# Feed-forward activations of a hybrid decoder trunk transposed by VectorE in 32x32 blocks

## The chip, the cores and the metric

The program runs on one core of a Trainium2 chip. The metric is the device time of one execution in microseconds (us), as the median over the runs. Engines are named as the profile names them: PE is TensorE (matmuls, and transposes as matmuls against an identity), PEld its weight loads, DVE is VectorE, ACT is ScalarE, POOL is GpSimd, SP is the queue that starts most DMAs.

## What is computed

Two layers, 256 tokens, 1024 channels, float32. Each layer is a token mixer (latent attention, a convolution module, a pooling mixer, merged by gates) and a feed-forward part. The change is in the feed-forward part alone:

```python
def ffn_sublayer(x, norm_pre, w_gate, w_up, w_down, norm_post):
    h = rms_norm(x, norm_pre)
    y = (jax.nn.silu(h @ w_gate) * (h @ w_up)) @ w_down
    return rms_norm(y, norm_post)
```

`w_gate` and `w_up` are 1024x2816, `w_down` is 2816x1024. The hidden activations `silu(...) * (...)` leave PE with the tokens on the partitions, and the product with `w_down` needs them with the 2816 hidden channels on the partitions: 22 tiles of 128 channels by 256 tokens. That transposition is what the change concerns.

## The kernel before

**Precision by splitting.** Every float32 product is made of three fp32r products: high part by high part, high by low, low by high (`mm3`, L395 to L399). So each weight and each activation has a high part (ACT rounds it, `hi`, `hi_T`) and a low part (DVE subtracts, `lo`, `lo_T`).

**The weight stream.** The weights come as 135 units per layer of 128x1024 floats (fewer columns in a few), through a ring of five slots (`RING = 5`). For unit u of the stream, SP loads `raw` into slot u % 5 when the low part of unit u-5 is done (`load`, L349); ACT makes the high part when the load has landed and PE has used unit u-5 (`hi`, L821, semaphore `unit_used`); DVE makes the low part after that (`lo`, L1144); PE uses the unit when the low part is done (`unit_ready`). One full unit is twelve matmuls with 512 columns on PE: two tiles of 128 tokens (t = 0, 1), twice three products each. So ACT's work for a unit can begin when PE has used the fifth unit before it, four units ahead of PE's need.

**The feed-forward part.** The unit numbers are those within the layer. Units 69 to 108 are five chunks F0 to F4 of 512 hidden channels each: four units of `w_gate` into the PSUM banks 0 and 1 of `acc`, then four of `w_up` into banks 2 and 3. Units 109 to 112 are the last chunk FL of 256 channels, with gate and up side by side in banks 0 and 1. Units 113 to 134 are `w_down` (`wide_group`, use "DOWN"), which accumulates in all four banks: its first two units are done for t = 1 (banks 2 and 3) and then for t = 0 (banks 0 and 1), and all later ones for t = 0 first.

When the gate half of a chunk is complete, ACT writes `silu` of it to `sg`. When the up half is complete, DVE multiplies (`hidden`, L1448 and L1452, for FL L1473) and writes the result to `hid`, which is the buffer `u_sb`; this frees the PSUM banks (semaphores `free`). PE transposes `hid` of chunk j-1 between the gate and the up half of chunk j, eight 128x128 blocks, into the two PSUM banks `tp` (`hid_transposes`, L786; names H0 to H9, and HL0, HL1 for FL with four blocks). ACT copies `tp` to `hT_hi` (`hi_T`), DVE writes `hT_lo` (`lo_T`).

PE can't begin DOWN for t = 0 before both tiles of FL's `hidden` have freed banks 0 and 1:

```python
                    def one(i, t, second):
                        if i == 0:
                            bank_free(2 * t, use)
                            bank_free(2 * t + 1, use)
```

**What sets the order.** Every engine works through its own list in the order in which the program is written, and waits only on semaphores. No scheduler moves anything. In the DVE's list the low halves of the units (`los`), `lo_T` and `hidden` stand in one fixed row.

Of the kernel before, what the change touches and what calls it, by code (L numbers as in the profile page):

```python
# [9 lines left out]
ALU = mybir.AluOpType  # L10
# [31 lines left out]
LAST_W = D_FF - 512 * FULL_CHUNKS  # L42

# [37 lines left out]
def fulls(pair, use):  # L81
# [7 lines left out]
       "M0", "M1", "M2", "M3", "F0", "F1", "F2", "F3"] + [f"H{i}" for i in range(10)] + ["HL0", "HL1"])  # L89
# [54 lines left out]
def build(nc, W, pool_w, par_d, const_d, gain_d, x_d, xc_d, pos_d, out_d):  # L144
    with ExitStack() as ctx:
# [3 lines left out]
        def sem(name):  # L149
            return ctx.enter_context(nc.semaphore(name))  # L150
# [58 lines left out]

        cq = gates[:, :, D:D + Q_RANK + CKV_W]  # L210
# [43 lines left out]
        last_silu = sem("last_silu")  # L254
        half_sq = sem("half_sq")
# [59 lines left out]
        def tp_emptied(eng, l, n):  # L315

            eng.wait_ge(tp_free[n % 2], l * (T_USES // 2) + n // 2 + 1)

# [75 lines left out]
        def _(pe):  # L394
# [23 lines left out]
            for l in range(LAYERS):  # L418
# [367 lines left out]
                def hid_transposes(name, chunk, tiles, bank):  # L786

                    for t in range(TOK):
                        acc_freed(pe, l, bank + t, chunk)
                        transposes(TPN[name] + t, [(hid[:, t, c * P:(c + 1) * P], P) for c in range(tiles)])  # L790

                for j in range(1, FULL_CHUNKS):
                    col_group(U_FFN + 8 * j, 4, 2, 512, 0, f"F{j}", XT)
                    hid_transposes(f"H{2 * (j - 1)}", f"F{j - 1}", 4, 2)
                    col_group(U_FFN + 8 * j + 4, 4, 2, 512, 1, f"F{j}", XT)

                def last_beside(i):
                    if i == 2:
                        hid_transposes("H8", "F4", 4, 2)

                col_group(U_LAST, 4, 2, 2 * LAST_W, 0, "FL", XT, beside=last_beside)

                def down_waits(i, t):
                    if i == 2 and t == 0:
                        hid_transposes("HL0", "FL", 2, 0)
                    if i % 4 == 0:
                        tp_emptied(pe, l, TPN["H0"] + i // 2 + t)
# [6 lines left out]
        def _(act):  # L814
# [3 lines left out]
            for l in range(LAYERS):  # L818
# [252 lines left out]
                entry(U_FFN, "F", R_F, "MIX", l, R_MIX, l * 4 + 2)  # L1071
                his(74, 77)
# [5 lines left out]
                for j in range(1, FULL_CHUNKS):  # L1078
                    his(U_FFN + 8 * j + 4, U_FFN + 8 * j + 8)
                    for t in range(TOK):  # L1080
                        bank(t, f"F{j}")
                        acc_freed(act, l, 2 + t, f"F{j - 1}")
                        act.activation(sg[:, t, :], acc[:, t, :], ACT.Silu, scale=rstd(l, R_F + t)
                                       ).then_inc(free[t], 1)
                    for t in range(TOK):
                        hi_T(f"H{2 * (j - 1) + t}", hT_hi[:, 4 * (j - 1):4 * j, tokens(t)])
                    his(U_FFN + 8 * j + 8, U_FFN + 8 * j + 12)

                his(113, 115)
                for t in range(TOK):  # L1090
                    hi_T(f"H{8 + t}", hT_hi[:, FT - 6:FT - 2, tokens(t)])
                his(115, 117)
# [6 lines left out]
                his(117, 119)  # L1099
                for t in range(TOK):  # L1100
                    hi_T(f"HL{t}", hT_hi[:, FT - 2:FT, tokens(t)])
                his(119, 135)
# [14 lines left out]
        def _(dve):  # L1117
# [23 lines left out]
            for l in range(LAYERS):  # L1141
# [305 lines left out]

                def hidden(t, use):  # L1448
                    bank(2 + t, use)
                    acc_freed(dve, l, t, use)  # L1450
                    stat_ready(dve, l, R_F + t)
                    dve.scalar_tensor_tensor(out=hid[:, t, :], in0=acc[:, 2 + t, :],  # L1452
                                             scalar=rstd(l, R_F + t), in1=sg[:, t, :],
                                             op0=ALU.mult, op1=ALU.mult).then_inc(free[2 + t], 1)

                for t in range(TOK):
                    hidden(t, "F0")
                for j in range(1, FULL_CHUNKS):
                    los(U_FFN + 8 * j + 4, U_FFN + 8 * j + 8)
                    for t in range(TOK):  # L1460
                        k = slice(4 * (j - 1), 4 * j)
                        lo_T(f"H{2 * (j - 1) + t}", hT_lo[:, k, tokens(t)], hT_hi[:, k, tokens(t)])
                    los(U_FFN + 8 * j + 8, U_FFN + 8 * j + 12)
                    for t in range(TOK):
                        hidden(t, f"F{j}")
                los(113, 115)
                for t in range(TOK):
                    lo_T(f"H{8 + t}", hT_lo[:, FT - 6:FT - 2, tokens(t)], hT_hi[:, FT - 6:FT - 2, tokens(t)])
                los(115, 117)
                for t in range(TOK):  # L1470
# [4 lines left out]
                                             op0=ALU.mult, op1=ALU.mult).then_inc(free[t], 1)  # L1475
                los(117, 119)
                for t in range(TOK):
                    lo_T(f"HL{t}", hT_lo[:, FT - 2:FT, tokens(t)], hT_hi[:, FT - 2:FT, tokens(t)])
                los(119, 135)
# [232 lines left out]
```

## Time and profile before

| | us |
|---|---|
| median of 3 runs | 804.0 (803.91 to 804.4) |
| the profiled execution | 804.11 |
| its span in the trace | 802.3 |
| PE busy | 794.7 (99%) |
| DVE busy | 556.8 (69%) |
| ACT busy | 427.5 (53%) |
| POOL busy | 78.7 (10%) |

The profiled execution is 1.8 us longer than its span, which is what lies around the program's own instructions. It is within 0.1 us of the median of the runs. Busy shares are means over the whole program. The engines' roles change from stage to stage, so a share says little about a single stage. The granted TensorE clock is 0.998 of full speed over the span.

### The profile page before, as it was taken

The page shows a single profiled execution, that of the slowest core. Times are in us where ns is not written, and L with a number is a line of the kernel's source. Part 1 is how long each engine was busy: PE and PEld are TensorE (multiplying, and loading weights), DVE is VectorE, ACT ScalarE, POOL GpSimd, SP SyncE. Part 2 cuts the span into 40 slices and gives each one's busy share as a digit, 9 for nine tenths or more (in the row PEclk, how much of TensorE's full clock was granted, in tenths as well). Part 3 has the DMA queues.
Part 4 walks back from the last instruction along what each step waited for, and adds up shares of the span by engine and source line. Part 5 has one row for each costly group of instructions (what it writes and reads, how often), then busy time and mean ns, then how long its engine had stood idle before and what let it go on. Part 6 is the DMA issues. An engine that isn't in the chain of part 4 may idle for free.

```text
span 802.3 us, 10124 instructions
## 1 busy us (share of the span) xinstructions
PE 794.7 (99%) x3828; PEld 671.7 (84%) x3828; DVE 556.8 (69%) x790; ACT 427.5 (53%) x604; POOL 78.7 (10%) x111
## 2 busy tenths in 40 slices
PE   9999999999999999999999999999999999999997
PEld 7998888888888888888889888888888888888885
DVE  6689999789674555554476979996877655555443
ACT  6587555554554444444475666565536544445431
POOL 1620000122300000000221100002304000000000
PEclk9999999999999999999999999999999999999999
DMA  9675444445575556555355644444563755555531
GB/s 358 220 251 172 146 153 152 157 153 189 178 245 192 184 177 203 168 197 188 129 199 191 214 158 145 144 158 157 167 226 132 259 186 185 183 183 165 205 129 52
DMA packets 41487, 145.47 MB, mean 181 GB/s; under 512 B 4656, under 2 KB 4656, under 8 KB 41440
## 3 DMA queue, kind: packets, MB, share of 16 engines
q1 hardware_dynamic: 41040, 143.15, 52.9%
q0 software_dynamic: 256, 1.16, 0.4%
q8 instruction: 30, 0.49, 0.2%
q10 hardware_dynamic: 144, 0.52, 0.2%
q14 instruction: 17, 0.14, 0.1%
HBM read 143.77 MB, written 1.05 MB: 181 GB/s over the span
## 4 chain that ended last, share of the span: by engine, by line
PE 98%; DMA 1%; ACT 0%; DVE 0%; DVEq 0%; POOLq 0%; issue 0%; SPq 0%; POOL 0%; ACTq 0%
PE acc L397 28%; PE acc L399 27%; PE acc L398 27%; PE acc L516 7%; PE tp L471 4%; PE misc L678 1%; PE tp L696 1%; PE tp L483 1%; DMA gates<-x_cols 1%; PE misc L638 0%; PE tp L654 0%; PE misc L397 0%; PE misc L399 0%; PE misc L398 0%; PE misc L640 0%; ACT w_hi L830 0%
## 5 line engine op out<-in xcount | busy, mean ns | idle before, releaser
L1156 DVE TENSOR_TENSOR w_lo<-raw,w_hi 128x1024 fp32r<-128x1024 f32 (+2 forms) x246 | 300.6, 1229 | 153.4 <-ACT w_hi L830 151.7
L830 ACT ACTIVATE w_hi<-raw 128x1024 fp32r<-128x1024 f32 (+2 forms) x252 | 259.8, 1041 | 197.5 <-PE acc L399 191.3
L397 PE MATMUL acc<-w_hi,xT_hi 128*128 128x512 f32 (+2 forms) x692 | 269.2, 389 | 0.0
L399 PE MATMUL acc<-w_hi,xT_lo 128*128 128x512 f32 (+2 forms) x692 | 265.2, 383 | 0.0
L398 PE MATMUL acc<-w_lo,xT_hi 128*128 128x512 f32 (+2 forms) x692 | 265.0, 383 | 0.0
L399 PEld LDWEIGHTS acc<-w_hi,xT_lo 128*128 128x128 f32 x692 | 129.9, 188 | 24.8
L398 PEld LDWEIGHTS acc<-w_lo,xT_hi 128*128 128x128 f32 x692 | 130.1, 188 | 23.5
L397 PEld LDWEIGHTS acc<-w_hi,xT_hi 128*128 128x128 f32 x692 | 130.1, 188 | 23.4
L397 PE MATMUL acc<-w_hi,hT_hi 128*128 128x512 f32 (+1 forms) x300 | 117.6, 392 | 0.0
L399 PE MATMUL acc<-w_hi,hT_lo 128*128 128x512 f32 (+1 forms) x300 | 116.3, 388 | 0.0
L398 PE MATMUL acc<-w_lo,hT_hi 128*128 128x512 f32 (+1 forms) x300 | 116.2, 387 | 0.0
L1231 DVE SCALAR_TENSOR_TENSOR cacc<-hcT,par,cacc 128x256 f32<-128x256 f32 x240 | 101.3, 480 | 0.0
L399 PEld LDWEIGHTS acc<-w_hi,hT_lo 128*128 128x128 f32 x300 | 56.3, 188 | 11.3
L398 PEld LDWEIGHTS acc<-w_lo,hT_hi 128*128 128x128 f32 x300 | 56.4, 188 | 10.9
L397 PEld LDWEIGHTS acc<-w_hi,hT_hi 128*128 128x128 f32 x300 | 56.4, 188 | 10.9
L1525 POOL TENSOR_SCALAR mean<-ssq 128x1 f32<-128x1 f32 x23 | 8.8, 384 | 453.1 <-ACT qk L849 452.6
L1184 DVE TENSOR_TENSOR hT_lo<-tp,hT_hi 128x512 fp32r<-128x512 f32 (+2 forms) x40 | 23.3, 619 | 19.5 <-ACT hT_hi L864 19.5
L864 ACT ACTIVATE hT_hi<-tp 128x512 fp32r<-128x512 f32 (+2 forms) x40 | 19.7, 542 | 18.6 <-PE tp L471 18.6
L1152 DVE SCALAR_TENSOR_TENSOR w_lo<-raw,par,w_hi 128x512 fp32r<-128x512 f32 (+1 forms) x30 | 25.0, 865 | 6.4 <-ACT w_hi L830 6.4
L1132 DVE TENSOR_TENSOR acc<-acc,gain 128x512 f32<-128x512 f32 x16 | 10.4, 692 | 25.6 <-ACT qk L849 22.6
L1017 ACT ACTIVATE qk<-tp 128x256 f32<-128x256 f32 (+1 forms) x16 | 7.9, 491 | 36.2 <-PE tp L471 36.2
L516 PE MATMUL acc<-w_hi,xT_hi 128*128 128x512 f32 x76 | 24.0, 396 | 0.8 <-ACT w_hi L830 0.8
(146 smaller groups left out, 631.9 us busy)
## 6 DMA issues: line engine op xcount, KB each, us to landing
raw<-weights SPq DMA_DIRECT2D x247, 512.0 KB, 3.4
raw<-weights SPq DMA_DIRECT2D x14, 384.0 KB, 3.5
raw<-weights SPq DMA_DIRECT2D x8, 288.0 KB, 3.9
gain<-gains SPq DMA_DIRECT2D x4, 512.0 KB, 6.8
x_sb<-x_rows SPq DMA_DIRECT2D x2, 512.0 KB, 9.4
out_rows<-x_sb SPq DMA_DIRECT2D x4, 256.0 KB, 2.1
const<-consts POOLq DMA_DIRECT2D x1, 896.0 KB, 7.9
gates<-x_cols SPq DMA_DIRECT2D x3, 256.0 KB, 7.5
```

The lines of the kernel that those rows point to most:

```text
L397: pe.matmul(out, a_hi, b_hi, start=start, stop=False)
L398: pe.matmul(out, a_hi, b_lo, start=False, stop=False)
L399: return pe.matmul(out, a_lo, b_hi, start=False, stop=stop)
L471: mm = pe.transpose(tp[0:rows, b, i * P:(i + 1) * P], src, ident)
L516: mm = pe.matmul(b, src[:, kt, tokens(t)], w[:, s, 512 * j:512 * (j + 1)], start=kt == 0 and src is xT_hi and w is w_hi, stop=last and kt ...
L830: ins = act.activation(w_hi[:, s, first:end], raw[:, s, first:end], ACT.Copy, scale=by)
L864: act.activation(dst, split3(tp[0:dst.shape[0], n % 2, 0:w], dst.shape[1]), ACT.Copy, scale=by).then_inc(tp_hi, 1)
L1132: dve.tensor_tensor(acc[:, 2 * t + h, :], acc[:, 2 * t + h, :], gain[:, k], ALU.mult).then_inc(yg_done, 1)
L1152: ins = dve.scalar_tensor_tensor(out=w_lo[:, s, first:end], in0=raw[:, s, first:end], scalar=par[:, l, col:col + 1], in1=f(w_hi[:, s, firs ...
L1156: ins = dve.tensor_tensor(w_lo[:, s, 0:width], raw[:, s, 0:width], f(w_hi[:, s, 0:width]), ALU.subtract)
L1184: dve.tensor_tensor(dst, split3(src, a), f(src_hi), ALU.subtract).then_inc(tp_free[n % 2], 1)
L1231: ins = dve.scalar_tensor_tensor(out=cacc[:, c, :], in0=src, scalar=w, in1=cacc[:, c, :], op0=ALU.mult, op1=ALU.add)
```

## The change

PE's transposes of the hidden activations are removed (44 of them in a layer), with the uses H0 to HL1 of the `tp` banks. In their place DVE transposes. One DVE instruction transposes blocks of 32x32 within 32 partitions, for up to four tiles of channels at a time (32 partitions by 128 elements, by 64 for FL), from partitions 32q of `hid` to partitions 32c of a buffer `placed`, which lies in a part of `gates` that is unused at that time. Sixteen of them (q and c from 0 to 3) turn one tile of 128 tokens of one chunk: `turn(j, b, t)`. ACT then makes `hT_hi` from `placed` (`hi_hidden`), and DVE `hT_lo` from `placed` and `hT_hi` (`lo_hidden`). Both undo the order of the blocks by their access patterns. Three semaphores are new: `turn_done`, `hid_hi` and `hid_lo`. PE waits in DOWN on `hid_lo` where it waited on `tp_free`.

```diff
+        placed = gates[:, 1, 0:D].rearrange("p (q t k j) -> p q t k j", q=QUADS, t=TOK, k=4)
...
                 for j in range(1, FULL_CHUNKS):
                     col_group(U_FFN + 8 * j, 4, 2, 512, 0, f"F{j}", XT)
-                    hid_transposes(f"H{2 * (j - 1)}", f"F{j - 1}", 4, 2)
                     col_group(U_FFN + 8 * j + 4, 4, 2, 512, 1, f"F{j}", XT)
...
+                def hi_hidden(j):
+
+                    for t in range(TOK):
+                        act.wait_ge(turn_done, TOK * (l * CHUNKS + j) + t + 1)
+                        act.activation(hid_part(hT_hi, j, t), placed_for(j, t), ACT.Copy).then_inc(hid_hi, 1)
...
+                def turn(j, b, t):
+
+                    k = hid_tiles(j).stop - 4 * j
+                    if l or j:
+                        dve.wait_ge(hid_lo, TOK * (l * CHUNKS + j - 1) + t + 1)
+                    dve.wait_ge(free[b + t], l * FREED[b // 2] + freed(b // 2, f"F{j}" if j < 5 else "FL") + 1)
+                    src = hid[:, t, 0:k * P].rearrange("p (k q j) -> p k q j", k=k, q=QUADS)
+                    for q in range(QUADS):
+                        for c in range(QUADS):
+                            ins = dve.transpose(placed[BLK * c:BLK * (c + 1), q, t, 0:k, :],
+                                                src[BLK * q:BLK * (q + 1), :, c, :])
+                    ins.then_inc(turn_done, 1)
...
                 for t in range(TOK):
                     hidden(t, "F0")
+                turn(0, 2, 0)
                 for j in range(1, FULL_CHUNKS):
-                    los(U_FFN + 8 * j + 4, U_FFN + 8 * j + 8)
-                    for t in range(TOK):
-                        k = slice(4 * (j - 1), 4 * j)
-                        lo_T(f"H{2 * (j - 1) + t}", hT_lo[:, k, tokens(t)], hT_hi[:, k, tokens(t)])
+                    los(U_FFN + 8 * j + 4, U_FFN + 8 * j + 6)
+                    turn(j - 1, 2, 1)
+                    los(U_FFN + 8 * j + 6, U_FFN + 8 * j + 8)
+                    lo_hidden(j - 1)
                     los(U_FFN + 8 * j + 8, U_FFN + 8 * j + 12)
                     for t in range(TOK):
                         hidden(t, f"F{j}")
+                    turn(j, 2, 0)
                 los(113, 115)
-                for t in range(TOK):
-                    lo_T(f"H{8 + t}", hT_lo[:, FT - 6:FT - 2, tokens(t)], hT_hi[:, FT - 6:FT - 2, tokens(t)])
+                turn(4, 2, 1)
                 los(115, 117)
+                lo_hidden(4)
                 for t in range(TOK):
                     bank(t, "FL")
```

After FL's `hidden` come `turn(5, 0, 0)`, two low halves, `turn(5, 0, 1)`, five low halves and `lo_hidden(5)`.

DVE's list around chunk F1 of the first layer. `w_lo` are low halves of weights, `u_sb` is written by `hidden`, `hT_lo` by `lo_T` or `lo_hidden`; each row's `x` is a count. Before:

```order
L1156 TENSOR_TENSOR w_lo<-raw,w_hi 128x1024 [waits hi_done] x7
L1452 SCALAR_TENSOR_TENSOR u_sb<-acc,rstd,sg 128x512 [waits r_done,free0,full1]
L1452 SCALAR_TENSOR_TENSOR u_sb<-acc,rstd,sg 128x512 [waits r_done,free1,unit_used]
L1156 TENSOR_TENSOR w_lo<-raw,w_hi 128x1024 [waits hi_done] x4
L1184 TENSOR_TENSOR hT_lo<-tp,hT_hi 128x4x128 [waits tp_hi] x2
L1156 TENSOR_TENSOR w_lo<-raw,w_hi 128x1024 [waits hi_done] x4
```

And now, where `gates` is the buffer `placed`:

```order
L1168 TENSOR_TENSOR w_lo<-raw,w_hi 128x1024 [waits hi_done] x7
L1485 SCALAR_TENSOR_TENSOR u_sb<-acc,rstd,sg 128x512 [waits r_done,free0,full1]
L1485 SCALAR_TENSOR_TENSOR u_sb<-acc,rstd,sg 128x512 [waits r_done,free1,unit_used]
L1469 STREAM_TRANSPOSE gates<-u_sb 32x128 [waits free2]
L1469 STREAM_TRANSPOSE gates<-u_sb 32x128 x15
L1168 TENSOR_TENSOR w_lo<-raw,w_hi 128x1024 [waits hi_done] x2
L1469 STREAM_TRANSPOSE gates<-u_sb 32x128 [waits free3]
L1469 STREAM_TRANSPOSE gates<-u_sb 32x128 x15
L1168 TENSOR_TENSOR w_lo<-raw,w_hi 128x1024 [waits hi_done] x2
L1476 TENSOR_TENSOR hT_lo<-gates,hT_hi 128x4x128 [waits hid_hi] x2
L1168 TENSOR_TENSOR w_lo<-raw,w_hi 128x1024 [waits hi_done] x4
```

The four low halves after `hidden` now stand in pairs behind sixteen transposes each.

DVE's list between the `hidden` of F4 and that of FL, first layer. Before:

```order
L1452 SCALAR_TENSOR_TENSOR u_sb<-acc,rstd,sg 128x512 [waits r_done,free1,unit_used]
L1156 TENSOR_TENSOR w_lo<-raw,w_hi 128x1024 [waits hi_done] x2
L1184 TENSOR_TENSOR hT_lo<-tp,hT_hi 128x4x128 [waits tp_hi] x2
L1156 TENSOR_TENSOR w_lo<-raw,w_hi 128x1024 [waits hi_done] x2
L1473 SCALAR_TENSOR_TENSOR u_sb<-acc,rstd,sg 128x256 [waits last_silu,full0]
L1473 SCALAR_TENSOR_TENSOR u_sb<-acc,rstd,sg 128x256 [waits last_silu,unit_used]
```

And now:

```order
L1485 SCALAR_TENSOR_TENSOR u_sb<-acc,rstd,sg 128x512 [waits free1,r_done,turn_done,unit_used]
L1469 STREAM_TRANSPOSE gates<-u_sb 32x128 [waits free2,hid_lo]
L1469 STREAM_TRANSPOSE gates<-u_sb 32x128 x15
L1168 TENSOR_TENSOR w_lo<-raw,w_hi 128x1024 [waits hi_done] x2
L1469 STREAM_TRANSPOSE gates<-u_sb 32x128 [waits free3,hid_lo]
L1469 STREAM_TRANSPOSE gates<-u_sb 32x128 x15
L1168 TENSOR_TENSOR w_lo<-raw,w_hi 128x1024 [waits hi_done] x2
L1476 TENSOR_TENSOR hT_lo<-gates,hT_hi 128x4x128 [waits hid_hi] x2
L1509 SCALAR_TENSOR_TENSOR u_sb<-acc,rstd,sg 128x256 [waits last_silu,full0,turn_done]
L1509 SCALAR_TENSOR_TENSOR u_sb<-acc,rstd,sg 128x256 [waits last_silu,unit_used]
```

Thirty-two transposes now stand ahead of FL's `hidden`, which frees banks 0 and 1.

## Rows read from the trace of the kernel before

**Rows 1.** The page's parts 1 (busy) and 4 (chain of waits, by engine).

```profile
PE 794.7 (99%) x3828; PEld 671.7 (84%) x3828; DVE 556.8 (69%) x790; ACT 427.5 (53%) x604; POOL 78.7 (10%) x111
...
PE 98%; DMA 1%; ACT 0%; DVE 0%; DVEq 0%; POOLq 0%; issue 0%; SPq 0%; POOL 0%; ACTq 0%
```

**Rows 2.** Timeline, PE, second layer: start us, duration us, engine, line, instruction.

```profile
644.59 1.03 PE L471 MATMUL tp<-const,u_sb 128*128 128x128 f32 x8
645.38 0.48 PE L397 MATMUL acc<-w_hi,xT_hi 128*128 128x512 f32 x1
645.69 0.39 PE L398 MATMUL acc<-w_lo,xT_hi 128*128 128x512 f32 x1
...
649.80 0.39 PE L398 MATMUL acc<-w_lo,xT_hi 128*128 128x512 f32 x1
...
660.90 0.39 PE L399 MATMUL acc<-w_hi,xT_lo 128*128 128x512 f32 x1
...
741.60 0.60 PE L471 MATMUL tp<-const,u_sb 128*128 128x128 f32 x4
741.95 0.47 PE L397 MATMUL acc<-w_hi,hT_hi 128*128 128x512 f32 x1
```

**Rows 3.** The chain that ended last, in order of time: start, us, what.

```profile
644.75 0.87 PE tp L471 x8
667.42 0.87 PE tp L471 x8
```

**Rows 4.** Timeline, DVE, second layer, one chunk; in brackets the idle time before.

```profile
645.99 1.29 DVE L1184 TENSOR_TENSOR hT_lo<-tp,hT_hi 128x512 fp32r<-128x512 f32 x2 [1.56 <-ACT hT_hi L864]
...
655.00 1.23 DVE L1156 TENSOR_TENSOR w_lo<-raw,w_hi 128x1024 fp32r<-128x1024 f32 x1 [1.49 <-ACT w_hi L830]
656.15 1.40 DVE L1452 SCALAR_TENSOR_TENSOR u_sb<-acc,rstd,sg 128x512 f32<-128x512 f32 x2
657.73 1.23 DVE L1156 TENSOR_TENSOR w_lo<-raw,w_hi 128x1024 fp32r<-128x1024 f32 x1 [0.18 <-ACT w_hi L830]
```

**Rows 5.** Timeline, ACT, second layer, the copy of the transposed chunk.

```profile
668.04 1.07 ACT L864 ACTIVATE hT_hi<-tp 128x512 fp32r<-128x512 f32 x2
671.14 1.06 ACT L830 ACTIVATE w_hi<-raw 128x1024 fp32r<-128x1024 f32 x1 [1.07 <-PE acc L399]
```

**Rows 6.** Timeline, DVE, attention stage of the first layer: short instructions.

```profile
99.83 0.43 DVE L1339 TENSOR_TENSOR misc<-misc,const 128x256 f32<-128x256 f32 x1
100.30 0.42 DVE L1342 TENSOR_REDUCE nmx<-misc 128x2 f32<-128x256 f32 x1
...
100.72 0.27 DVE L1356 TENSOR_TENSOR qk<-tp,rinv 128x128 f32<-128x128 f32 x1
100.91 1.21 DVE L1156 TENSOR_TENSOR w_lo<-raw,w_hi 128x1024 fp32r<-128x1024 f32 x1
102.04 1.67 DVE L1231 SCALAR_TENSOR_TENSOR cacc<-hcT,par,cacc 128x256 f32<-128x256 f32 x4
```

**Rows 7.** DVE's groups by form: busy us, mean ns, idle before.

```profile
L1184 DVE TENSOR_TENSOR hT_lo<-tp,hT_hi 128x512 fp32r<-128x512 f32 x28 | 18.2, 686 | 17.6 <-ACT hT_hi L864 17.6
...
L1184 DVE TENSOR_TENSOR hT_lo<-tp,hT_hi 128x256 fp32r<-128x256 f32 x8 | 3.0, 420 | 0.0
...
L1315 DVE TENSOR_SCALAR diag<-const,crstd 128x128 f32<-128x128 f32 x4 | 1.0, 286 | 1.6 <-POOL crstd L1583 1.6
```

**Rows 8.** Timeline, second layer: DVE, `hidden` of F4 and FL.

```profile
724.15 1.40 DVE L1452 SCALAR_TENSOR_TENSOR u_sb<-acc,rstd,sg 128x512 f32<-128x512 f32 x2
...
736.93 0.48 DVE L1473 SCALAR_TENSOR_TENSOR u_sb<-acc,rstd,sg 128x256 f32<-128x256 f32 x1 [0.52 <-ACT sg L1096]
```

**Rows 9.** Timeline, PE, second layer: the first matmul of DOWN for t = 0.

```profile
738.88 0.39 PE L397 MATMUL acc<-w_hi,hT_hi 128*128 128x512 f32 x1
```

**Rows 10.** Windows at the end: us, busy (x) of each engine, PEclk, DMA share, GB/s.

```profile
796.00:797.00 1.00, 0.62 (x3) 0.19 (x1) 0.00 (x0) 0.28 (x1) 0.00 (x0) 1.00 0.00 0
...
798.00:799.00 1.00, 0.00 (x0) 0.00 (x0) 0.73 (x2) 0.00 (x0) 0.37 (x1) 0.94 0.00 0
799.00:800.00 1.00, 0.00 (x0) 0.00 (x0) 0.81 (x2) 0.00 (x0) 0.00 (x0) 0.50 0.00 0
```

## What the change should do to the time

> **What bounds the kernel now.** I read the busy shares and the chain of waits first. PE is busy for 99% of the span and makes 98% of the chain [rows 1], so everything that leaves PE's list is time, unless another engine then comes late. Next come the timelines of PE, DVE and ACT in the feed-forward part of the second layer. PE starts a matmul of 512 columns every 0.2265 us (49 of them from 649.80 to 660.90, [rows 2]), so a unit of twelve is 2.72 us and a chunk of eight units 21.75 us. The chain shows the transposes of successive chunks 22.67 us apart [rows 3]: the difference of 0.92 us is PE's price for eight transposes. In DVE's timeline nearly every low half of a weight comes after 1.5 us of waiting for ACT [rows 4], which itself waits for PE to release a slot. DVE therefore follows PE with some 45% of a chunk to spare, and the ring gives it a lead of four units over PE's need. That spare time is what the change spends.
>
> **What is removed.** Eight transposes delay the next matmul by 0.79 us, and the one behind it comes 0.31 instead of 0.23 us later: 0.87 us, as the chain also says [rows 2, 3]. I take 0.9, between this and 0.92. The four of FL cost 0.35 + 0.09 = 0.44 us [rows 2]. A layer has five blocks of eight and one of four: 4.94 us, two layers 9.9 us. All of it lies on the path. With nothing late the profiled execution's 804.1 us would become 794.2.
>
> **What is added, per instruction.** No row of before has a transpose on DVE, nor an instruction that writes to other partitions than it reads. Call x the time from one such instruction to the next. The rows bound it. An instruction of 128 elements was followed by the next start after 0.19 us (100.72 to 100.91, [rows 6]); there neighbours overlap. The same size takes 0.286 us from start to end on SBUF [rows 7], and where an instruction needs the result of the one before it starts 0.04 us after its end (99.83 + 0.43 to 100.30, [rows 6]): 0.33. A transposed block can't leave before its 32 elements are in, and an element costs 1.04 ns (686 less 420 ns for 256 elements, [rows 7]), which adds up to 0.03: the upper end is 0.36, the lower 0.19. I take 0.31, that is, neighbours that don't overlap and most of the fill, since each of the sixteen goes to another 32 partitions than the one before, unlike the overlapping pairs; its nearest row is the 0.286.
>
> The Trainium skill ("DVE: Perf Modes", section on the three transpose paths) gives 311 ns for a VectorE transpose of 128x128 in bf16, and advises TensorE for a full 128x128 transpose where PSUM will do. By that figure the sum is the one below. No run here shows it yet.
>
> **What is added, per chunk.** DVE's own work in a chunk is eight low halves at 1.14 us (100.91 to 102.04 and 655.00 to 656.15, [rows 4, 6]), two `hidden` (1.33: the pair's 1.40 less the overlap of 0.08) and two parts of the activations (1.21, likewise) [rows 4]: 11.7 us. With 32 transposes it is 11.7 + 32x = 21.6 us at 0.31, against PE's 21.75. It just fits, and the lag that would otherwise grow from chunk to chunk begins at x = 0.314. Inside the chunk the ring has to cover the two bursts. `hidden` ends some 1.1 us after PE has begun the next gate half. The third low half behind it, with both bursts in front, is done at 1.1 + 16x + 2.3 + 16x + 1.2 = 4.6 + 32x = 14.5 us. PE needs it after four loaded units and two more, at 16.3. So PE doesn't wait there, with 1.8 us to spare.
>
> ACT's copy reads SBUF instead of PSUM and stands behind the second burst; the weights' high parts that are queued behind it start at 14 us instead of 12. ACT has 1.07 us of waiting before such a part and more before later ones [rows 5], and DVE reaches them only at 17, so I cost it at nothing. SP's loads wait for the low halves: one done at 14.5 us has its successor landed some 3.5 us later by the page, while the slot is released by PE at 19. That is nothing too, but would cost if DVE came later by 1 us.
>
> **What becomes late: FL.** DVE must run `hidden` of FL before PE may begin DOWN in banks 0 and 1. Before, it ended at 737.41 and PE started there at 738.88 [rows 8, 9], 1.5 us later. FL has four units, not eight, but the change puts both bursts of F4 into it. From the moment when PE begins FL, PE comes to banks 0 and 1 after four units and two halves: 5 x 2.72 = 13.6 us. DVE: 1.1 until `hidden` of F4 is done (725.55 against PE's start at 738.88 - 13.6 - 0.87 = 724.4), a burst, two low halves 2.3, a burst, two low halves 2.3, the activations' low parts 1.2, `hidden` of FL 0.9: 7.8 + 32x = 17.7 us. PE waits 4.1 us in each layer, 8.2 us in all. Only x below 0.18 would hide it, which lies under every bound.
>
> Behind it the two bursts of FL have 64 elements per instruction: x less 64 x 1.04 ns = 0.243, or 3.9 us per burst. Unit 117 is ready 5.0 us after PE goes on and needed at 8.2, unit 119 at 11.2 and needed at 13.6. So nothing more is lost.
>
> **The clock.** At the end of before, PE stops within the window from 796 to 797, and the granted clock is 0.94 from 798 to 799 and 0.50 after it [rows 10], the lower level of 1.2 GHz. It fell about 2.3 us after the last matmul. A wait of 4 us would let it fall in each layer. No row shows how soon it rises again. If it takes as long as the fall, PE does half its work for 2.3 us and loses 1.15 us; twice, 2.3 us. The bounds are 0 and about double, 5 us.
>
> **Sum:** 804.1 - 9.9 + 8.2 + 2.3 = 804.7 us. The profiled execution is 0.1 us over the median, so the same number stands for the median: 804.6. The gain is real and is given back at one place.
>
> **Rivals.**
> *Overlap.* If transposes to different partitions overlap like the 128-element pair, x is 0.19 to 0.24. At 0.20 FL's `hidden` is done at 14.2, PE waits 0.6 us per layer, too short for the clock: 794.2 + 1.2 = 795.4; at 0.24 it is 798. The overlapping row speaks for it. The alternating partitions speak against it.
> The Trainium skill ("DVE: Perf Modes", section on two Vector instructions with no wait between them) says that an instruction whose output starts in another group of 32 partitions than the last output begins only when all earlier ones have finished. By that rule this rival falls; no row of before shows it.
> *VectorE is the bound* (the slower side). From x = 0.314 on, DVE's chunk is longer than PE's, and each of the four further chunks of a layer pushes FL later by 32x - 10.05, on top of 7.8 + 32x - 13.6 at FL. At the upper end of 0.36 that is 4 x 1.5 + 5.7 = 11.6 us per layer: 794.2 + 23.2 + 2.3 = 819.7. At 0.33 it is 810. For it speaks that the margin is only 0.15 us in a chunk; against it that the upper end adds up every surcharge.
> *The clock stays up* or x is 0.28: 794.2 + 6.2 to 8.2 = 800.4 to 802.4. The same mechanism, a small gain.
> *The removed transposes don't pay*, because PE waits for something else at the same places: 804.1 + 8.2 + 2.3 = 814.6. PE's column shows no idle time there, so this is unlikely.
>
> **How the numbers follow.** The forecast, neighbours one after the other with x from 0.28 to 0.32 and a clock that falls, spans 800.4 to 807 and has 0.40. The same with the clock up has 0.12, overlap 0.27, VectorE as the bound 0.18, the last rival 0.03. Faster than 802.5 (0.2% is about what a measurement of this kernel can tell from no change) are overlap, the clock rival and a small piece of the forecast: 0.43. Within 0.2% lies about half of the forecast and a little more: 0.24. Slower is the rest, 0.33. For the range I leave out the fastest tip of overlap and the slow half of VectorE as the bound, 0.15 together: 795 to 816. The forecast's own range is 800 to 807.
>
> **What would show it.** The time from one DVE transpose to the next: near 0.31, with 0.20 for overlap and 0.33 or more for the bound. PE at 99% but for one gap per layer of some 4 us before DOWN's matmuls for t = 0, released by FL's `hidden`, and a granted clock of 0.5 behind it. DVE without idle time from F0 to FL. Chunks of PE 21.75 us apart. Gaps of PE at the third up unit of a chunk would mean the bound; no gap before DOWN would mean that my list of what stands in front of FL's `hidden` is wrong.

## The result, and the profile after

| | before | after |
|---|---|---|
| median of the runs | 804.21 us | 807.2 us (806.27 to 808.52) |
| the profiled execution | 804.11 | 806.27 |
| its span | 802.3 | 804.5 |

The change costs 3.0 us, 0.4% (ratio 1.0039, 95% interval 1.0025 to 1.0054). The time lies in the predicted range, 2.6 us above the forecast and 0.2 above the forecast's own range. The profiled execution is the shortest of five; the trace is read for what it shows, 2.2 us, and the other 0.9 us are taken up where the clock is.

The page of after, its parts 1 and 4, answers to [rows 1]:

```profile
PE 788.0 (98%) x3740; PEld 664.4 (83%) x3740; DVE 660.2 (82%) x1174; ACT 428.1 (53%) x604; POOL 78.6 (10%) x111
...
PE 71%; DVE 24%; issue 3%; DMA 1%; ACT 1%; DVEq 0%; POOLq 0%; SPq 0%; POOL 0%; ACTq 0%
```

PE has 88 instructions and 6.7 us of busy time less (some 10 less for the removed transposes, 3.4 more for slow matmuls, see below), DVE 384 instructions and 103 us more. DVE's 24% of the chain must not be read as its price: the chain is followed back from a moment when PE waited for DVE, and as DVE has no pause from one chunk to the next, it stays on DVE back to `hidden` of F0. What DVE costs PE stands in the view of the waits (engine and line, what it waited for: us in all, times, longest):

```profile
DVE w_lo L1168 <- ACT w_hi L839: 62.1, 53, 2.8
...
PE acc L419 <- DVE u_sb L1509: 8.6, 2, 4.3
```

PE's two waits for DVE's `u_sb` are for FL's `hidden`, one in each layer, the place that the prediction named. DVE's own waiting for ACT's high parts, 151.7 us before, is 62.1: that is the spare time that was spent.

**The gap.** Timeline of PE, first layer, where DOWN goes from its products for t = 1 to those for t = 0, and at the end the same place in the second layer (start, duration, instruction; in brackets the idle time before):

```profile
339.40 0.39 PE L421 MATMUL acc<-w_hi,hT_lo 128*128 128x512 f32 x1
344.13 0.53 PE L419 MATMUL acc<-w_hi,hT_hi 128*128 128x512 f32 x1 [4.34 <-DVE u_sb L1509]
344.45 0.63 PE L420 MATMUL acc<-w_lo,hT_hi 128*128 128x512 f32 x1
...
347.44 0.57 PE L421 MATMUL acc<-w_hi,hT_lo 128*128 128x512 f32 x1
347.85 0.39 PE L419 MATMUL acc<-w_hi,hT_hi 128*128 128x512 f32 x1
348.08 0.39 PE L420 MATMUL acc<-w_lo,hT_hi 128*128 128x512 f32 x1
...
735.15 0.39 PE L421 MATMUL acc<-w_hi,hT_lo 128*128 128x512 f32 x1
739.83 0.47 PE L419 MATMUL acc<-w_hi,hT_hi 128*128 128x512 f32 x1 [4.29 <-DVE u_sb L1509]
```

From start to start 4.73 us pass where 0.23 would do: 4.50 us lost. In the second layer it is 4.68 (735.15 to 739.83), 4.45 lost. Then nine matmuls take 3.72 us (344.13 to 347.85) instead of 2.04, and ten in the second layer 3.95 (739.83 to 743.78) instead of 2.27: 1.7 us lost each time. The windows of the stretch in the first layer say why (us; busy and count of PE, PEld, DVE, ACT, POOL; PEclk; DMA share, GB/s):

```profile
343.00:344.00 1.00, 0.00 (x0) 0.00 (x0) 1.00 (x4) 0.36 (x1) 0.00 (x0) 1.00 1.13 307
344.00:345.00 1.00, 0.87 (x3) 0.75 (x4) 0.95 (x5) 0.00 (x0) 0.00 (x0) 0.70 0.59 233
345.00:346.00 1.00, 1.00 (x4) 0.81 (x3) 0.95 (x5) 0.00 (x0) 0.00 (x0) 0.50 0.46 184
...
347.00:348.00 1.00, 1.00 (x4) 0.81 (x3) 0.93 (x5) 0.95 (x1) 0.00 (x0) 0.59 0.00 0
348.00:349.00 1.00, 1.00 (x6) 0.79 (x5) 1.00 (x1) 0.19 (x1) 0.00 (x0) 1.00 0.00 0
```

The granted clock is still 1.00 while PE stands still. It falls to 0.50, the level of 1.2 GHz, only after PE has gone on, and by the windows it stays there for 3.4 us, in both layers. So of 2.2 us in the profiled execution, 8.95 are the two gaps, 3.4 the slow matmuls behind them, and -10.1 remain for the removed transposes.

**DVE.** Its timeline in the second layer, from `hidden` of F4 to FL:

```profile
721.59 1.40 DVE L1485 SCALAR_TENSOR_TENSOR u_sb<-acc,rstd,sg 128x512 f32<-128x512 f32 x2
722.90 5.04 DVE L1469 STREAM_TRANSPOSE gates<-u_sb 32x128 f32<-32x128 f32 x16
727.98 2.36 DVE L1168 TENSOR_TENSOR w_lo<-raw,w_hi 128x1024 fp32r<-128x1024 f32 x2
730.25 5.05 DVE L1469 STREAM_TRANSPOSE gates<-u_sb 32x128 f32<-32x128 f32 x16
735.33 2.36 DVE L1168 TENSOR_TENSOR w_lo<-raw,w_hi 128x1024 fp32r<-128x1024 f32 x2
737.61 1.29 DVE L1476 TENSOR_TENSOR hT_lo<-gates,hT_hi 128x512 fp32r<-128x512 f32 x2
738.82 0.87 DVE L1509 SCALAR_TENSOR_TENSOR u_sb<-acc,rstd,sg 128x256 f32<-128x256 f32 x2
739.60 3.97 DVE L1469 STREAM_TRANSPOSE gates<-u_sb 32x64 f32<-32x64 f32 x16
743.60 2.36 DVE L1168 TENSOR_TENSOR w_lo<-raw,w_hi 128x1024 fp32r<-128x1024 f32 x2
```

No idle time, and the order is the one that the prediction added up. A burst of sixteen takes 5.08 us (722.90 to 727.98): x = 0.3175 us. With 64 elements it is 4.00 / 16 = 0.25. And one whole chunk, first layer, from `hidden` to the next `hidden`:

```profile
238.76 1.40 DVE L1485 SCALAR_TENSOR_TENSOR u_sb<-acc,rstd,sg 128x512 f32<-128x512 f32 x2
...
260.54 1.40 DVE L1485 SCALAR_TENSOR_TENSOR u_sb<-acc,rstd,sg 128x512 f32<-128x512 f32 x2
```

It is 21.78 us, against 21.75 for PE. PE doesn't wait within the chunks.

### The profile page after: what moved, and what is told of

Read it like the earlier page. It is cut to its first block, busy times and chain, and to the rows that moved or that the text cites. A ratio compares the mean times of both kernels' runs of the same rounds, so it can differ in the third digit from the quotient of the medians.

```text
span 804.5 us, 10348 instructions
## 1 busy us (share of the span) xinstructions
PE 788.0 (98%) x3740; PEld 664.4 (83%) x3740; DVE 660.2 (82%) x1174; ACT 428.1 (53%) x604; POOL 78.6 (10%) x111
## 4 chain that ended last, share of the span: by engine, by line
PE 71%; DVE 24%; issue 3%; DMA 1%; ACT 1%; DVEq 0%; POOLq 0%; SPq 0%; POOL 0%; ACTq 0%
PE acc L419 19%; PE acc L421 19%; PE acc L420 19%; DVE gates L1469 12%; DVE w_lo L1168 9%; PE acc L538 7%; PE tp L493 3%; DVE hT_lo L1476 2%; PE misc L700 1%; PE tp L718 1%; DVE u_sb L1485 1%; PE tp L505 1%; DMA gates<-x_cols 1%; PE misc L660 0%; PE tp L676 0%
## 5 line engine op out<-in xcount | busy, mean ns | idle before, releaser
L1168 DVE TENSOR_TENSOR w_lo<-raw,w_hi 128x1024 fp32r<-128x1024 f32 (+2 forms) x246 | 295.8, 1226 | 63.4 <-ACT w_hi L839 62.1
L1469 DVE STREAM_TRANSPOSE gates<-u_sb 32x128 f32<-32x128 f32 (+1 forms) x384 | 111.8, 291 | 4.9
L538 PE MATMUL acc<-w_lo,xT_hi 128*128 128x512 f32 x76 | 23.5, 391 | 0.0
```

The source lines that it names most:

```text
L538: mm = pe.matmul(b, src[:, kt, tokens(t)], w[:, s, 512 * j:512 * (j + 1)], start=kt == 0 and src is xT_hi and w is w_hi, stop=last and kt ...
L1168: ins = dve.tensor_tensor(w_lo[:, s, 0:width], raw[:, s, 0:width], f(w_hi[:, s, 0:width]), ALU.subtract)
L1469: ins = dve.transpose(placed[BLK * c:BLK * (c + 1), q, t, 0:k, :], src[BLK * q:BLK * (q + 1), :, c, :])
```

## The experiments

The theory after the result: the gain for the removed transposes is there in full; DVE's transposes don't overlap because the partitions change from one to the next; this makes FL's `hidden` late, and the gap lets the clock fall. Each run below takes away or enlarges one link of it. Diffs are against the kernel after.

### One transpose instead of sixteen

```diff
-                    for q in range(QUADS):
-                        for c in range(QUADS):
-                            ins = dve.transpose(placed[BLK * c:BLK * (c + 1), q, t, 0:k, :],
-                                                src[BLK * q:BLK * (q + 1), :, c, :])
+                    ins = dve.transpose(placed[0:BLK, 0, t, 0:k, :], src[0:BLK, :, 0, :])
```

> Of the sixteen transposes of a token tile only the first is left, so the feed-forward activations are mostly not transposed; everything else is the changed kernel. It measures what leaving PE's transposes out is worth when nothing comes late. My theory (0.9 us per eight transposes and 0.44 per four, all of it on the path) expects 804.2 - 9.9 = 794.3 us, no gap of PE before DOWN and a granted clock of 0.998. The rival that PE waits for something else at the same places expects a time near 804, or at least well above 795.

Measured: 794.15 us (794.02 to 794.21), ratio to before 0.9875 (0.9861 to 0.9888). PE's waits for FL's `hidden` are gone, and the granted clock is 0.998, as in before.

So removing PE's transposes is worth 10.1 us, and everything that the change gives back hangs on the time that DVE spends on the bursts.

### Matmuls in the gap

```diff
                 def down_waits(i, t):
+                    if i == 0 and t == 0:
+                        pe.wait_ge(misc_free[1], (l + 1) * M_USES)
+                        for _ in range(FILL):
+                            pe.matmul(misc[:, 1, :], hT_hi[:, 0, 0:P], w_hi[:, (base + U_DOWN) % RING, 0:512],
+                                      start=True, stop=True)
```

> The changed kernel with 18 matmuls of 512 columns into an unused PSUM bank, whose result nobody reads, just before PE's wait for the last hidden tiles: 18 x 0.2265 = 4.1 us of work inside the gap of 4.5. Theory (the gap also lets the granted clock fall, which costs 1.7 us or more per layer on top of the wait): the wait is as long as before, the clock stays at 1.00 behind it, and the time is 804.2 - 10 + 9 = 803.2 us, some 4 below the 807.2 of the changed kernel. Rival (the slow matmuls behind the gap have another cause, such as DVE's transposes contending for memory): they stay slow, and the time stays at 807.

Measured: 803.28 us (803.05 to 803.93), ratio to before 0.999 (0.9981 to 0.9999), with 18 matmuls of no use in each layer. PE's timeline in the first layer:

```profile
339.52 0.39 PE L422 MATMUL acc<-w_hi,hT_lo 128*128 128x512 f32 x1
339.74 4.24 PE L819 MATMUL misc<-w_hi,hT_hi 128*128 128x512 f32 x18
344.21 0.47 PE L420 MATMUL acc<-w_hi,hT_hi 128*128 128x512 f32 x1 [0.23 <-DVE u_sb L1515]
344.52 0.39 PE L421 MATMUL acc<-w_lo,hT_hi 128*128 128x512 f32 x1
```

The useful matmuls are as far apart as in after (4.69 us here, 4.73 there), yet those behind the gap come every 0.23 us from the second on. The mean granted clock is 1.000 instead of 0.994. So 3.9 us of after's median (807.2 - 803.3) are the clock's and not the wait's. The profiled executions are 3.0 us apart (806.27 and 803.28), near the 3.4 us counted above. After's five executions lie 2.3 us apart, and their time goes with the clock: 806.27 and 806.62 us at 0.994, 807.2 at 0.992, 808.07 and 808.52 at 0.990.

### The partitions of the transposes

Three kernels issue the same number of transposes of the same size, but into an unused part of `gates`, so the transposition itself is left out (`spare` holds sixteen places; the line that sets it up is not shown). In the first neither the input's nor the output's partitions change within a burst, in the second the output's alone, in the third the input's alone:

```diff
+                            ins = dve.transpose(spare[0:BLK, 4 * q + c, 0:k, :], src[0:BLK, :, c, :])
```

```diff
+                            ins = dve.transpose(spare[BLK * c:BLK * (c + 1), 4 * q + c, 0:k, :], src[0:BLK, :, c, :])
```

```diff
+                    for c in range(QUADS):
+                        for q in range(QUADS):
+                            ins = dve.transpose(spare[0:BLK, 4 * q + c, 0:k, :], src[BLK * q:BLK * (q + 1), :, c, :])
```

> The same number and size of DVE transposes, but all sixteen read partitions 0 to 31 and write partitions 0 to 31 (of a spare buffer), so the output isn't the transposition. Theory (neighbours can't overlap because their partitions change): the time from one to the next falls from 0.318 us to 0.20 to 0.24, the wait at DOWN to 0.6 to 1.8 us per layer, the clock stays up, and the kernel takes 795.5 to 798 us. Rival (a transpose never overlaps with its neighbour, whatever the partitions): the step stays at 0.318 and the time at 807.

> As the one before, but the sixteen go to partitions 32c with c changing at each instruction, while all read partitions 0 to 31 (so again not the transposition). If the change of the output's partitions alone keeps neighbours apart, the step is 0.318 us as in the changed kernel and the time near 807; if only the change of the input's does, the step is that of the run in which nothing changes.

> As the run in which neither changes, but the sixteen read partitions 32q with q changing at each instruction, while all write partitions 0 to 31 (so again not the transposition). With a changing output alone the step was 0.316 us, with no change 0.195. If a change of the input's partitions keeps neighbours apart as well, the step is 0.316 and the time 806 to 808; if only the output's change counts, 0.195 and 795.2.

Measured: neither, 795.24 us (795.21 to 795.34), ratio to before 0.9888 (0.9875 to 0.9902); output alone, 808.02 and input alone, 806.45, one execution each, so their times aren't to be told from after's. DVE's groups by form and PE's wait; of neither:

```profile
L1471 DVE STREAM_TRANSPOSE gates<-u_sb 32x128 f32<-32x128 f32 x320 | 63.7, 259 | 0.0
...
PE acc L419 <- DVE u_sb L1510: 0.5, 2, 0.3
```

of output alone (PE waits 8.5 us in two waits):

```profile
L1471 DVE STREAM_TRANSPOSE gates<-u_sb 32x128 f32<-32x128 f32 x320 | 96.5, 302 | 4.1
```

of input alone:

```profile
L1471 DVE STREAM_TRANSPOSE gates<-u_sb 32x128 f32<-32x128 f32 x320 | 96.0, 300 | 4.1
```

and of after:

```profile
L1469 DVE STREAM_TRANSPOSE gates<-u_sb 32x128 f32<-32x128 f32 x320 | 96.8, 302 | 4.1
L1469 DVE STREAM_TRANSPOSE gates<-u_sb 32x64 f32<-32x64 f32 x64 | 15.1, 236 | 0.8
```

The figures behind the bar are busy us, mean ns of one and idle us before. 320 instructions keep DVE busy for 63.7 us where neither changes and for 96 to 97 us where either does. In the timeline a burst of neither is 3.12 us from its start to the next instruction's:

```profile
722.92 3.19 DVE L1471 STREAM_TRANSPOSE gates<-u_sb 32x128 f32<-32x128 f32 x16
726.04 2.31 DVE L1168 TENSOR_TENSOR w_lo<-raw,w_hi 128x1024 fp32r<-128x1024 f32 x2
```

That is 0.195 us per instruction, against 0.316 with the output changing, 0.314 with the input changing and 0.3175 in after. So an instruction overlaps with the one before it, as the pair of 128 elements in [rows 6] did, until either its input or its output moves to other partitions. In after both move at every fourth instruction, and its step is hardly longer, so a change of both costs about as much as one. The Trainium skill ("VectorE: DVE Perf Modes", section on two Vector instructions with no wait between them) holds an instruction back on either change, and the traces agree: 0.316 us with the output's change, 0.314 with the input's, 0.195 without any. The real transposition has to go from each of four groups to each of four, so no order of the sixteen avoids it.

### Four more transposes in each burst

```diff
+                    for c in range(QUADS):
+                        ins = dve.transpose(spare[BLK * c:BLK * (c + 1), 0, 0:k, :],
+                                            src[BLK * 3:BLK * 4, :, c, :])
```

> Four more transposes per burst, into a spare buffer that nobody reads: twenty instead of sixteen. Theory (from a step of 0.314 us x 32 per chunk on, VectorE's chunk is longer than PE's 21.75 us, and then every further microsecond of it is time): VectorE's chunk is 11.7 + 40 x 0.3175 = 24.4 us, 2.65 over PE's, four times, and the wait at DOWN is 7.8 + 12.7 - 13.6 = 6.9 us: 17.5 us per layer, 794.2 + 35 = 829.2, with a fallen clock (3.4 or more) 832.6. Rival (only the stretch before DOWN counts, the ring covers the rest): 794.2 + 2 x 6.9 + 3.4 = 811.4.

Measured: 833.32 us (832.43 to 833.65), ratio to before 1.0362 (1.0346 to 1.0378), 26.1 us more than after. PE's waits:

```profile
PE acc L419 <- DVE w_lo L1168: 13.7, 8, 2.4
...
PE acc L419 <- DVE u_sb L1514: 13.4, 2, 6.8
```

One of DVE's chunks is now 24.32 us (239.04 to 263.36), 8 x 0.3175 = 2.54 more, and PE waits for low halves within the chunks as well, 13.7 us in eight waits. The clock fell there too: behind three of its five waits of 2.2 to 2.4 us the windows show 0.50, from 0.5 to 1.5 us after PE had gone on, and behind the two others they don't. By the prediction's rule a layer pays 2.54 five times, 25.4 us for two, against 26.1 measured. With sixteen the lag grows by 0.03 us per chunk. So after stands just past the point from which VectorE is the bound: whatever a chunk on DVE grows beyond it is time.

### FL in a buffer of its own

The order puts F4's second burst ahead of FL's `hidden` because both use `hid`. With FL in `hc`, which lies unused here, that burst can stand behind it, and PE gets banks 0 and 1 earlier. ACT's list is moved likewise.

```diff
+        hid_last = hc
...
                 los(113, 115)
-                turn(4, 2, 1)
                 los(115, 117)
-                lo_hidden(4)
-                dve.wait_ge(turn_done, TOK * (l * CHUNKS + 5))
...
-                turn(5, 0, 0)
+                turn(4, 2, 1)
                 los(117, 119)
+                lo_hidden(4)
+                los(119, 120)
+                turn(5, 0, 0)
+                los(120, 122)
                 turn(5, 0, 1)
-                los(119, 124)
+                los(122, 124)
                 lo_hidden(5)
```

> FL's hidden tiles go to a buffer of their own (the convolution's, idle at this time), so that they needn't wait for the second burst of F4: in VectorE's list they stand ahead of that burst and of F4's low parts, and in ACT's list silu of FL ahead of F4's high parts. All sixteen transposes stay at 0.3175 us. Theory (the whole loss is the place of these bursts): VectorE reaches FL's hidden at 1.2 + 5.1 + 4.6 = 10.9 us after PE begins FL, about when its PSUM banks are full, and ends it at 12.2, before PE's 13.6. No gap, clock 0.998, 794.2 to 795 us. Rival (VectorE's total load of the layer is what costs): it comes late elsewhere in DOWN and the time stays above 800.

Measured: 794.38 us (794.12 to 794.52), ratio to before 0.9878 (0.9865 to 0.9892). Page, waits, and DVE's timeline in the second layer:

```profile
PE 783.7 (99%) x3740; PEld 661.5 (83%) x3740; DVE 659.6 (83%) x1174; ACT 428.1 (54%) x604; POOL 79.1 (10%) x111
...
PE acc L539 <- ACT w_hi L840: 2.1, 1, 2.1
PE misc L439 <- DVE diag L1132: 1.2, 1, 1.2
```

```profile
717.24 5.04 DVE L1471 STREAM_TRANSPOSE gates<-u_sb 32x128 f32<-32x128 f32 x16
722.31 4.63 DVE L1170 TENSOR_TENSOR w_lo<-raw,w_hi 128x1024 fp32r<-128x1024 f32 x4
726.86 0.47 DVE L1508 SCALAR_TENSOR_TENSOR hc<-acc,rstd,sg 128x256 f32<-128x256 f32 x1
727.75 0.48 DVE L1508 SCALAR_TENSOR_TENSOR hc<-acc,rstd,sg 128x256 f32<-128x256 f32 x1 [0.42 <-ACT sg L1109]
728.15 5.04 DVE L1471 STREAM_TRANSPOSE gates<-u_sb 32x128 f32<-32x128 f32 x16
```

DVE does the same 384 transposes with the same 5.04 us per burst, and is as busy as in after. The gap is gone all the same, and with it the fall of the clock. The time is within 0.3 us of the kernel that does a sixteenth of the transposes. So the loss was not the transposes' work but one burst (5.1 us) and two parts of activations (1.2) in front of FL's `hidden`. The run moves both lists at once and doesn't tell them apart: `hidden` also needs ACT's `silu` of FL, which in after began at 735.87, behind the copy of the second burst, and begins here at 725.82.

### Both token tiles in one instruction

```diff
-                    src = hid[:, t, 0:k * P].rearrange("p (k q j) -> p k q j", k=k, q=QUADS)
-                    for q in range(QUADS):
+                    src = hid[:, :, 0:k * P].rearrange("p t (k q j) -> p t k q j", k=k, q=QUADS)
+                    for q in range(2 * t, 2 * t + 2):
                         for c in range(QUADS):
-                            ins = dve.transpose(placed[BLK * c:BLK * (c + 1), q, t, 0:k, :],
-                                                src[BLK * q:BLK * (q + 1), :, c, :])
+                            ins = dve.transpose(placed[BLK * c:BLK * (c + 1), q, :, 0:k, :],
+                                                src[BLK * q:BLK * (q + 1), :, :, c, :])
```

A burst has eight transposes of 256 elements instead of sixteen of 128. The waits are adapted: a burst now needs `hidden` of both tiles.

> One transpose for both token tiles: 32 partitions by 256 elements (128 for FL), eight per burst instead of sixteen, order otherwise as in the changed kernel. From the steps of 0.3175 us at 128 elements and 0.25 at 64 I expect 0.45 us at 256, a burst of 3.6 us, the wait at DOWN 7.8 + 7.2 - 13.6 = 1.4 to 1.6 us per layer, too short for the clock to fall: 794.2 + 3.1 = 797.3 us. Rival (a transpose's time isn't fixed cost plus elements, each 32x32 block pays again): a step of 0.6 us and 807 again.

Measured: 798.09 us (797.94 to 798.35), ratio to before 0.9925 (0.9913 to 0.9938). DVE's groups, its timeline and PE's waits:

```profile
L1470 DVE STREAM_TRANSPOSE gates<-u_sb 32x256 f32<-32x256 f32 x160 | 69.8, 436 | 3.5
...
717.81 1.41 DVE L1486 SCALAR_TENSOR_TENSOR u_sb<-acc,rstd,sg 128x512 f32<-128x512 f32 x2
719.35 3.58 DVE L1470 STREAM_TRANSPOSE gates<-u_sb 32x256 f32<-32x256 f32 x8
722.96 2.36 DVE L1168 TENSOR_TENSOR w_lo<-raw,w_hi 128x1024 fp32r<-128x1024 f32 x2
...
PE acc L419 <- DVE u_sb L1510: 3.3, 2, 1.7
```

A burst is 3.6 us long instead of 5.08. It starts 1.54 us after the first `hidden` and not 1.31, since its first transpose needs the second one's end too. PE is idle for 1.7 us per layer, and from start to start 1.8 us are lost where I expected 1.4 to 1.6. That is most of why the time is 0.8 us over what I expected. Behind this shorter gap the clock stays up: the matmuls of DOWN come every 0.23 us from the second on.

### Both of these

Its diff is the last two together.

> Both repairs together: FL's hidden tiles in a buffer of their own, and one transpose for both token tiles (eight of 256 elements per burst). VectorE's work in a chunk falls from 21.8 to 18.9 us. Theory (with FL's bursts out of the way PE alone sets the time, and VectorE's spare time is worth nothing): 794.2 us, the same as with the own buffer alone (794.4) and as with one transpose in sixteen (794.2). Rival (the own buffer alone still loses something to VectorE's full chunk): 0.3 us or more below 794.4.

Measured: 793.85 us (793.64 to 793.96), ratio to before 0.9873 (0.9857 to 0.989). By the medians this is 0.5 us below the kernel with the own buffer (794.38), which is what the expectation named as the rival's sign (0.3 or more). The medians alone can't settle it: the two kernels were measured beside runs of before of 803.98 and 804.16 us, and against these they differ by 0.35 us, well inside the intervals of their ratios. The traces speak against the rival. The profiled spans differ by 0.4 us, and by the chains of both kernels 0.30 us of it are there already where PE transposes 33 us after the start (33.12 against 33.42), before the feed-forward part of the first layer. It is 0.44 at 612 us, in the second layer's mixer (612.38 against 612.82), and 0.47 at PE's last matmul (786.12 against 786.59). Once DVE is no longer waited for, less work on it brings next to nothing, 0.17 us at most. This is the fastest kernel run, 1.3% faster than before, and beats both kernels of the change.

## Why the prediction was right, and where it was off

**What is removed**: 9.9 us predicted, 10.1 measured with one transpose in sixteen (804.24 - 794.15). Right; a price of 0.9 us for eight instructions of PE, read from the chain's step, held.

**x**: 0.31 taken, 0.3175 measured, inside its bounds of 0.19 and 0.36. The reason given (no overlap, since each goes to other partitions) was right: where nothing changes the same transposes follow each other after 0.195 us. A change of the input's partitions, which the prediction doesn't name, holds them as well. The rows gave only the bounds; that 0.31 came so near within them was in part luck. The estimate of the short ones, 0.243, came out at 0.25, and 1.04 ns per element at 1.055 ((0.3175 - 0.25) / 64). The mean duration of 302 ns lies near the 311 ns of the Trainium skill ("VectorE: DVE Perf Modes", section on the three transpose paths), though that figure is for 128x128 in bf16 and this one for 32x128 in float32. The advice of the Trainium skill ("VectorE: DVE Perf Modes", section on rules for kernel authors) to use TensorE for a 128x128 transpose where PSUM will do is borne out by the change as it was made (+3.0 us) and is not by the kernels with another order or another size of transpose (-9.8 and -6.1 us).

**The chunks**: DVE 21.6 against 21.75 predicted, 21.78 measured. The margin of 0.15 us was used up by 32 x 0.0075 = 0.24 us of x, less what the rest came out lower. It made no wait inside a chunk, but the overshoot of 0.03 us adds up to some 0.1 over four chunks (`hidden` of F4 starts 87.13 us after that of F0 in the first layer and 87.08 in the second, where PE needs 86.98). By the prediction's own mark of x = 0.314 the kernel is already, just barely, the rival in which VectorE is the bound. That was closer than its 0.18 made it sound. The price of that rival is shown by the four added transposes.

**What becomes late**: 4.1 us per layer at FL's `hidden`, 8.2 in all, predicted; 4.50 and 4.45 measured. By its own formula, 7.8 + 32 x 0.3175 - 13.6 = 4.36, so x makes 0.24 of the difference per layer, and the 0.1 that is left is what the lag of the chunks adds up to. The list of what stands in front was right: moving one burst and the two parts of activations out of it removed the gap.

**The clock**: this is the term that was mis-sized. Predicted were 1.15 us per layer, 2.3 in all, with bounds of 0 and 5. The profiled execution shows 3.4, and the medians of after and of the kernel with matmuls in the gap 3.9. I let the clock stay low as long as it had taken to fall at the end of before, 2.3 us. It stayed low for 3.4 us in each layer here, and for 6.8 us where the output alone changes. There it fell about a microsecond before PE went on in the first layer (at 344.01) and two before it in the second, and the matmuls behind the two gaps lost 2.8 and 2.35 us. The windows of that kernel in the first layer:

```profile
343.00:344.00 1.00, 0.00 (x0) 0.02 (x1) 1.00 (x4) 0.24 (x1) 0.00 (x0) 0.50 1.13 205
...
344.00:346.00 2.00, 1.99 (x5) 1.62 (x6) 1.88 (x8) 0.00 (x0) 0.00 (x0) 0.50 0.55 225
...
348.00:350.00 2.00, 2.00 (x7) 1.57 (x6) 2.00 (x2) 0.50 (x2) 0.00 (x0) 0.56 0.04 4
```

Those matmuls lose 1.7 us more than the ones of after (5.1 against 3.4), and that is the difference between the two profiled executions (808.02 and 806.27).

Nearly the whole error of 2.6 us is these two terms: 0.75 us from the gaps (8.95 less 8.2) and 1.1 to 1.6 from the clock, less 0.2 for what was removed. Another 0.2 is the median of before, 804.0 in the forecast and 804.2 in the result. With the measured terms the sum is 804.2 - 10.1 + 8.95 + 3.9 = 807.0, against 807.2.

**The signs**: the forecast of 804.6 meant no change that can be measured, the chip shows a small loss. The two signs were near enough that 0.0075 us of x and a microsecond of the clock decided; the chances (0.43, 0.24, 0.33) said so. What weighed too much in them was overlap at 0.27: a single pair on the same partitions spoke for it, and the kernel has no such pair.

**The rivals**: *overlap* falls for the real transposition, but its price was sound: 795.4 us was worked out for x = 0.20, and 795.24 is what the kernel measured whose partitions don't change (x = 0.195). *VectorE as the bound* has just begun to hold (0.03 us per chunk) and is the case in full from the next microsecond on. *The clock stays up* fell with PE's 0.63 us matmuls, and its time, 800.4 to 802.4, was a little low: with the clock kept up by matmuls it is 803.3, since the gaps are longer. *The removed transposes don't pay* fell at once with one transpose in sixteen.

**ACT and SP at nothing**: right. ACT waits for the second burst, as predicted, and the delay reaches no matmul: none of PE's waits in the feed-forward part is for ACT or for a load. The timeline of ACT in after:

```profile
735.34 0.63 ACT L1086 ACTIVATE hT_hi<-gates 128x512 fp32r<-128x512 f32 x1 [3.56 <-DVE gates L1469]
```

**Not settled**: why the clock falls before PE goes on in some executions and after it in others, in gaps of nearly the same length (4.2 to 4.3 us idle). That the slower executions of after (clock 0.992 and 0.990) have the long stretch of 6.8 us in one or in both layers fits their means, but they have no trace, so it isn't shown. Open too is what the last 0.14 to 0.17 us between the two fastest kernels come from.

## What to carry to other kernels

Work moved to an engine with idle time is free only up to the next thing that the bounding engine needs from it: for each buffer or bank that the moved work stands in front of, add up the other engine's list from the last common event, and compare it with the time until the need. Where one such place comes out late, as here by 4.5 us, look first whether a buffer of its own lets the late step go ahead of the moved work; it turned +3.0 us into -9.8 without one instruction less. And count a gap of a few microseconds on TensorE at more than its length, here 4.5 us of waiting and 1.7 to 2.8 more behind it.

## What the runs showed of the hardware

- A VectorE transpose of 32x128 float32 follows the one before after 0.195 us when both its input and its output start in the same group of 32 partitions as before, and after 0.314 to 0.3175 us when either or both change. Printed durations differ less (259 against 300 to 302 ns): the step from start to start is what counts.
- With the partitions changing, the step is 0.25 us for 64 elements, 0.3175 for 128 and 0.45 for 256. Larger instructions are cheaper per element, and two of 128 cost 0.635 where one of 256 costs 0.45.
- TensorE's granted clock fell to the lower level of 1.2 GHz at a gap of 4.3 us (idle). In after it fell only after PE had gone on, and the slow stretch of 3.4 us lay wholly on useful matmuls, which lost 1.7 us. In the kernel in which the output's partitions alone change it fell one to two microseconds before PE went on and stayed low for 6.8 us, and 2.35 to 2.8 us were lost. The two gaps of 1.7 us (both token tiles in one instruction) left it up; behind gaps of 2.2 to 2.4 us (four more transposes) it fell three times out of five. Matmuls of no use in the long gap kept it up and gave back 3.9 us.
